# Transposed x laid out by tile, a first token tile in halves, set-up work moved behind the first rotation

### What is the reference?

```python
def _trunk(x, pos, past, norm_a, w_in_a, lam_a, subln_a, w_out_a, ...):
    h = _rmsnorm(x, norm_a[l])                       # 1024 wide
    q, k, v, g = jnp.split(h @ w_in_a[l], [A_QK, 2 * A_QK, 2 * A_QK + A_WIDTH], axis=-1)
    q, k = _rope(q, pos), _rope(k, pos)              # 16 parts of 64 each
    lam = exp(sum(lq[0] * lq[1])) - exp(sum(lq[2] * lq[3])) + lam_init
    o = _attend(...)                                 # softmax(q1 k1) - lam * softmax(q2 k2), times v
    o = _rmsnorm(o, subln_a[l]) * (1.0 - lam_init)
    x = x + (o * silu(g)) @ w_out_a[l]
    ...                                              # shared latent K/V, then layer 1, final norm
```

### What does the change do?

Four things, all at the start of layer 0. The host lays out x transposed tile by tile, so that a partition's row of a tile is one stretch of 4 KB in place of eight of 512 bytes; the first tile is loaded and split in two halves, the second half's split standing behind the first weight piece's. VectorE's set-up (lambda, gain, masks) moves from ahead of step 0 to the end of step 0, and ScalarE's two exponentials of it to the end of its step 0. The squares of x, and the token factors and scaled rotation tables made from them, come in the step that uses them, and not one or two steps ahead. TensorE does the rest of unit 1's projection before it turns unit 0, and the seven loads of rotation tables become one.

```diff
             def load_xT(p):
                 at = rows(p)
-                wait(sp, x_lo, p - 1)
-                sp.dma_start(xraw[:, p % 2, :, :], dram["xT"][:, at].rearrange("(k p) n -> p k n", p=P)).then_inc(xT_loaded[p % 2], 16)
+                wait(sp, x_lo, p if p >= 2 else 0)
+                sp.dma_start(xraw[:, p % 2, :, :], dram["xT"][at, :].rearrange("p (k n) -> p k n", k=KC)).then_inc(xT_loaded[p % 2], 16)
+
+            def load_first_xT():
+                for half, loaded in enumerate((xT_loaded[0], x0_loaded)):
+                    sp.dma_start(xraw[:, 0, 4 * half:4 * half + 4, :], dram["xT"][rows(0), 512 * half:512 * half + 512]
+                                 .rearrange("p (k n) -> p k n", k=4)).then_inc(loaded, 16)
...
             def prologue():
-                load_xT(0)
                 sp.dma_start(ga[:], dram["norm_a"]).then_inc(ga_loaded, 16)
+                load_first_xT()
                 sp.dma_start(consts["small"][:], dram["small"]).then_inc(ga_loaded, 16)
...
-                for p, t in enumerate(role.tiles[1:], 1):
-                    sp.dma_start(cs[:, p, :], dram["cs"][:, t * 96:(t + 1) * 96]).then_inc(cs_loaded, 16)
+                t = role.tiles[1]
+                sp.dma_start(cs[:, 1:N, :], dram["cs"][:, t * 96:(t + N - 1) * 96].rearrange("p (t n) -> p t n", n=96)).then_inc(cs_loaded, 16)
...
             def project(c, part):
                 for kc in part:
-                    if c < N and kc == 0:
-                        pe.wait_ge(x_lo, c + 1)
+                    if c == 0 and kc in (0, 4):
+                        pe.wait_ge(x_lo, 1 + kc // 4)
+                    elif c < N and kc == 0:
+                        pe.wait_ge(x_lo, c + 2)
...
                     project(1, range(0, 4))
                     first = 4
                 elif c == 1:
-                    first = 4
+                    project(1, range(4, KC))
...
-                if proj:
+                if proj and c != 1:
                     project(c, range(first, cut))
...
+            def split_first_x(half):                     # ScalarE; VectorE's is the same with the subtraction
+                act.wait_ge((xT_loaded[0], x0_loaded)[half], 16)
+                part = slice(4 * half, 4 * half + 4)
+                act.activation(xTh[:, part, 0:P], xraw[:, 0, part, :], ACT.Copy).then_inc(x_hi, 1)
...
             def prepare(c, proj):
-                if c + 2 < N:
-                    square_x(c + 2)
...
                 if mid:
                     exps(c - 1, 1)
-
-            split_x(0)
+                if c >= 1 and c + 1 < N:
+                    square_x(c + 1)
+                if c == 0:
+                    act.wait_ge(lam_step, 2)
+                    for j in range(2):
+                        act.activation(lams[:, 2 + j:3 + j], lams[:, j:j + 1], ACT.Exp).then_inc(lam_exp, 1)
+
+            split_first_x(0)
             act.wait_ge(ga_loaded, 32)
             for n in range(ITEMS):
                 split_item(n)
+                if n == 0:
+                    split_first_x(1)
...
-            act.wait_ge(lam_step, 2)
-            for j in range(2):
-                act.activation(lams[:, 2 + j:3 + j], lams[:, j:j + 1], ACT.Exp).then_inc(lam_exp, 1)
             run_steps(step)
...
                 if proj:                                 # VectorE, the rotation of unit c
                     t = c % N
+                    if 1 <= c < N:
+                        scale_rotation(c)
...
                 if c + 2 < N:
                     split_x(c + 2)
-                if c + 1 < N:
-                    scale_rotation(c + 1)
                 if proj and role.sample:
                     for n in items_in(c):
                         split_item(n)
+                if c == 0:
+                    prepare_gains()
+                    prepare_masks()
...
-            prepare_gains()
-            dve.wait_ge(masks_loaded, 48 if role.shared else 32)
-            ...                                          # the four lines of masks that prepare_masks() now holds
             run_steps(step)
...
-                if c + 1 < N:                            # GpSimd, behind the rotation's sums
-                    token_factor(c + 1)
+                if 1 <= c < N:
+                    token_factor(c)
...
+def by_tile(x):
+    return np.ascontiguousarray(x.reshape(TILES, P, KC, P).transpose(0, 3, 2, 1).reshape(TOK, D))
```

More of the change, by code:

```diff
@@ L195, in layer_a_heads @@
         squared, cchain, coef_ready, og_ready = sem("a_squared"), sem("a_cchain"), sem("a_coef_ready"), sem("a_og_ready")
+        x0_loaded = sem("a_x0_loaded")
         xT_loaded, xin_loaded = ([sem(f"a_{n}_loaded{j}") for j in range(2)] for n in ("xT", "xin"))
@@ L415, in step @@
                     turn_a(c - 2, 1)
-                if proj and cut < KC:
+                if proj and c != 1 and cut < KC:
                     project(c, range(cut, KC))
@@ L556, in split_x, with split_first_x @@
             def split_x(p):
-                dve.wait_ge(x_hi, p + 1)
+                dve.wait_ge(x_hi, p + 2)
                 dve.tensor_tensor(xTl[:, :, p * P:(p + 1) * P], xraw[:, p % 2, :, :], f32(xTh[:, :, p * P:(p + 1) * P]),
                                   ALU.subtract).then_inc(x_lo, 1)
+            def split_first_x(half):
+                dve.wait_ge(x_hi, half + 1)
+                part = slice(4 * half, 4 * half + 4)
+                dve.tensor_tensor(xTl[:, part, 0:P], xraw[:, 0, part, :], f32(xTh[:, part, 0:P]), ALU.subtract).then_inc(x_lo, 1)
             def scale_rotation(p):
@@ L565, in scale_rotation @@
                 else:
-                    dve.wait_ge(cs_loaded, 16 * (N - 1))
+                    dve.wait_ge(cs_loaded, 16)
                 dve.wait_ge(r_ready, p + 1)
@@ L583, in prepare_gains, with prepare_masks @@
                 dve.tensor_scalar(sub[:], sub[:], 0.5 * (1.0 - LAM_INIT), None, ALU.mult).then_inc(setup, 1)
+            def prepare_masks():
+                dve.wait_ge(masks_loaded, 48 if role.shared else 32)
+                own_mask = P if role.shared else 0
+                dve.tensor_copy(consts["mask_q"][:, 0:2 * P], masks[:, 0:2 * P])
+                dve.tensor_copy(consts["mask_q"][:, 2 * P:3 * P].rearrange("p (c n) -> p c n", c=role.copies),
+                                masks[:, own_mask:own_mask + role.rows].unsqueeze(1).to_broadcast([P, role.copies, role.rows]))
+                dve.tensor_copy(consts["mask_k"][:, 0:MASK_K], masks[:, 2 * P:]).then_inc(masks_ready, 1)
+                for mp, (_, other) in enumerate(halves):
+                    dve.tensor_scalar(ql[other, mp, :], ident[other, :], 0.0, None, ALU.mult)
             def maximum(m, mp):
@@ L1782, in tables @@
             "block_add": np.zeros((P, P), f), "small": np.tile(np.array([[-0.5, EPS]], f), (P, 1)), "cs": np.ascontiguousarray(cs)}
+def by_tile(x):
+    import numpy as np
+    return np.ascontiguousarray(x.reshape(TILES, P, KC, P).transpose(0, 3, 2, 1).reshape(TOK, D))
 def own_rows_first(arrays, core):
@@ L1790, in own_rows_first @@
     if copies == 1:
-        return arrays
+        return {**arrays, "xT": by_tile(arrays["x"])}
     tile, rows = max(OWN[core]), P // copies
@@ L1803, in own_rows_first @@
     cs[:, tile, :] = cs[order, tile, :]
-    return {**arrays, "block_add": np.outer(chunk == 0, chunk == 1).astype(np.float32) * np.float32(-1e30), "x": arrays["x"][tokens], "xT": np.ascontiguousarray(arrays["xT"][:, tokens]), "mask_q": mq, "mask_k": mk,
+    return {**arrays, "block_add": np.outer(chunk == 0, chunk == 1).astype(np.float32) * np.float32(-1e30), "x": arrays["x"][tokens], "xT": by_tile(arrays["x"][tokens]), "mask_q": mq, "mask_k": mk,
             "cs": cs.reshape(P, TILES * 96)}
@@ L1819 @@
     arrays["x"] = np.concatenate([n["x_prompt"].reshape(1024, D), n["x_sample"].reshape(P, D)])
-    arrays["xT"] = arrays["x"].T
     arrays["w_in_a"] = n["w_in_a"][0].reshape(KC, P, 4, HEADS, P).transpose(3, 0, 1, 2, 4).reshape(HEADS * D, 512)
@@ L1849 @@
     dram = {k: nc.dram_tensor(f"in_{k}", a.shape, mybir.dt.from_np(a.dtype), kind="ExternalInput").ap()
-            for k, a in arrays.items()}
+            for k, a in own_rows_first(arrays, 0).items()}
     dram["core"] = nc.dram_tensor("in_core", (1, 1), I32, kind="ExternalInput").ap()
```

### What did one profiled run look like?

One profiled execution on the slowest core, in us unless ns is written; L12 is line 12 of the kernel. 1 busy time (PEld: TensorE's weight loads), 2 busy tenths in 40 slices (PEclk: granted clock), 3 DMA queues, 4 the chain that ended last, 5 costly groups with the idle time before them and its releaser, 6 DMA issues. The chain is left out here.

```text
span 849.4 us, 12644 instructions; the slowest of 8 cores (679.2 to 849.4 us)
## 1 busy us (share of the span) xinstructions
PE 767.5 (90%) x4004; PEld 628.8 (74%) x4004; DVE 513.3 (60%) x1249; ACT 455.0 (54%) x1299; POOL 255.9 (30%) x530
## 2 busy tenths in 40 slices
PE   4699999999999999999999999984999996786875
PEld 3578888888888888888888888864788876664662
DVE  3588767767757767767776776762443433357413
ACT  4677656656666656665765565652332322347332
POOL 0254434434444434444434434431000001210000
PEclk9899999999999999999999999997899998799788
DMA  7751111111111111111111111102534216346300
GB/s 218 232 170 45 41 35 45 38 48 37 49 32 47 37 35 45 50 36 47 32 41 44 47 38 31 48 29 86 153 106 115 60 47 193 112 126 197 113 19 21
DMA packets 55495, 62.57 MB, mean 74 GB/s; under 512 B 7104, under 2 KB 39872, under 8 KB 55424
## 3 DMA queue, kind: packets, MB, share of 16 engines
q1 hardware_dynamic: 55424, 61.71, 24.7%
HBM read 55.63 MB, written 6.06 MB: 73 GB/s over the span
## 5 line engine op out<-in xcount | busy, mean ns | idle before, releaser
L111 PE MATMUL core_a_pj<-core_wide_h,core_a_xTh 128*128 128x512 f32 x512 | 215.3, 421 | 12.0 <-DVE core_wide_l L548 10.6
L112 PE MATMUL core_a_pj<-core_wide_l,core_a_xTh 128*128 128x512 f32 x512 | 203.8, 398 | 0.0
L113 PE MATMUL core_a_pj<-core_wide_h,core_a_xTl 128*128 128x512 f32 x512 | 203.7, 398 | 0.0
L483 ACT ACTIVATE core_a_p<-core_a_sc,core_a_nmax 128x256 f32<-128x256 f32 (+7 forms) x128 | 94.8, 742 | 73.2 <-DVE core_a_nmax L597 69.8
L111 PEld LDWEIGHTS core_a_pj<-core_wide_h,core_a_xTh 128*128 128x128 f32 x512 | 97.6, 191 | 30.5 <-issue 10.6
L113 PEld LDWEIGHTS core_a_pj<-core_wide_h,core_a_xTl 128*128 128x128 f32 x512 | 97.1, 190 | 23.8
L112 PEld LDWEIGHTS core_a_pj<-core_wide_l,core_a_xTh 128*128 128x128 f32 x512 | 97.9, 191 | 17.7
L698 POOL TENSOR_TENSOR core_a_roped<-core_a_xcos,core_a_xsin 128x128 f32<-128x128 f32 x128 | 82.9, 667 | 74.0 <-DVE core_a_xsin L644 74.0
L469 ACT ACTIVATE core_a_aT<-core_a_tr 128x512 f32<-128x512 f32 (+2 forms) x96 | 47.2, 492 | 106.9 <-PE core_a_tr L375 106.9
L597 DVE TENSOR_REDUCE core_a_nmax<-core_a_sc 128x1 f32<-128x256 f32 (+7 forms) x128 | 97.0, 758 | 4.4
L390 PE MATMUL core_a_o<-core_a_v,core_a_aT 128*128 128x128 f32 x576 | 77.4, 280 | 0.5 <-ACT core_a_aT L469 0.4
(11 more groups left out here) (190 smaller groups left out, 1381.4 us busy)
## 6 DMA issues: line engine op xcount, KB each, us to landing
core_a_raw<-in_w_in_a SPq DMA_DIRECT2D x64, 256.0 KB, 2.8
core_p_raw<-in_w_b SPq DMA_DIRECT2D x24, 192.0 KB, 3.0
core_a_xraw<-in_xT SPq DMA_DIRECT2D x8, 512.0 KB, 4.5
core_oin<-in_x SPq DMA_DIRECT2D x8, 512.0 KB, 5.4
scratch_o<-core_a_og SPq DMA_DIRECT2D x64, 64.0 KB, 1.5
core_oin<-scratch_o SPq DMA_DIRECT2D x8, 512.0 KB, 5.4
core_oa_x<-in_x SPq DMA_DIRECT2D x8, 512.0 KB, 4.1
core_w_out_b<-in_w_out_b SPq DMA_DIRECT2D x2, 2048.0 KB, 19.3
```

Source lines behind the costliest of these rows:

```text
L111: pe.matmul(out, stat[0], mov[0], start=first, stop=False)
L112: pe.matmul(out, stat[0], mov[1], start=False, stop=False)
L113: return pe.matmul(out, stat[1], mov[0], start=False, stop=last)
L483: act.activation(dst.rearrange("p (b n) -> p b n", b=len(ch)), sc[:, ch[0][0]:ch[0][0] + len(ch), 0:ch[0][2]], ACT.Exp, bias=nmax[:, mp:mp ...
```

### How fast was the old version?

| | before |
|---|---|
| median of 3 runs | 849.32 us (846.86 to 862.93) |
| the profiled execution's own time | 851.57 us |
| span of the slowest core in it (core 7) | 849.4 us |
| cores 4 to 7 / core 2 / core 3 / cores 0 and 1 | 849.0, 847.9, 845.2, 849.4 / 832.2 / 810.8 / 679.2, 715.6 us |
| TensorE busy over the span of core 7 | 767.5 us (90%) |
| VectorE, ScalarE, GpSimd busy | 513.3, 455.0, 255.9 us |
| loads of x transposed: 8, of 512.0 KB | 4.5 us from issue to landing (median) |
| loads of weight pieces: 64, of 256.0 KB | 2.8 us from issue to landing (median) |
| one split of a whole token tile, first 70 us: ScalarE L447, VectorE L558 | 1050 ns, 1225 ns |
| one split of a weight piece, first 70 us: ScalarE L439, VectorE L548 | 714 ns, 754 ns |

### Faster or slower?

Run time went up by 1.3%.

The changed kernel is slower: 858.8 us against 848.9 us (medians of 14 runs each), ratio 1.013 with a 95% interval of 1.0113 to 1.0147. The profiled execution took 864.09 us, 5.3 us more than the median; its slowest core, core 5, spans 861.7 us.

What follows compares the result with a forecast made beforehand. The prediction took TensorE to bound the kernel, with the change acting only on the first 35 us on cores 4 to 7. First scores 3.7 us sooner gave 849.3 - 3.7 = 845.6 us, predicted as 845.5 us (840.0 to 849.5 us).

Steps and rivals of the forecast that it cites:

- hardly any idle time: TensorE behind the first scores: almost no idle time there, so the 3.7 us gained before them stays.
- one way to a slower end: Tile 2 or lambda late, ScalarE's copies start after 32 us, later squares hold up the first head's rotations: about 851 us.
- The gain ahead of the first scores: First 35 us on cores 4 to 7: first scores 3.7 us sooner than 34.17 us.
- the first matmul 1.5 us sooner: TensorE's start: halved first tile saves half of 1.05 and 1.2 us of splits, and a little of the transfer.
- the rotation freed of the set-up: First rotation follows its projection at once; the rest of unit 1's projection fills most of TensorE's 5.2 us wait.
- the first scores at 30.5 us: TensorE's first scores on cores 4 to 7: at about 30.5 us instead of 34.17 us.
- both first projections before the turn: TensorE, start of layer 0: through with both projections at about 23 us.
- the landing of tile 2 at about 24 us: Load of token tile 2: issued at about 20 us, some 6 us to land, less 2 us.
- the 2 us that the prediction had taken off: Load of token tile 2: landing 2 us sooner through longer rows and an earlier issue.
- its 6 us to land: Load of token tile 2: some 6 us from issue to landing, before the 2 us taken off.
- the chain that the prediction drew up: From tile 2's landing to first scores: splits 2.3 us, lambda 1.2 us, ScalarE's and VectorE's copies and masks 3 us.

### Why was the prediction wrong?

The prediction was 845.5 us (840.0 to 849.5 us); the changed kernel took 858.8 us against 848.9 us before. A unit below is one token tile in one head, eight to a head on cores 4 to 7.

**The main cause.** The kernel got 1.3% slower because the squares of x moved to the end of ScalarE's step: the square of tile c + 1 at the end of step c, in place of that of tile c + 2 earlier in the step, behind its copies of q and k. The kernel before with only this part (squares, token factors and rotation tables late) took 860.1 us against 848.6 us, ratio 1.0125; the changed kernel, with all the other parts as well, has 1.013. With the squares put back, one step earlier and behind the copies of q and k, and factors and tables still late, the changed kernel took 852.3 us. The prediction had priced this part at nothing: it said that behind the first scores TensorE has hardly any idle time, so that a gain made before them stays. That step failed. Low idle time in the kernel before told only that its feeders kept up, not that they would with a step less of lead. From the first softmax of unit 0 to that of unit 7 the changed kernel took 69.7 us in place of 59.6 us: 10.1 us, about as much as the medians differ (858.8 - 848.9 = 9.9 us). Below, the stretch means this time.

**How the late square costs it, first way.** A square frees the buffer that SyncE's next load of x wants. SyncE issues in order, and the weight piece that ScalarE splits in that step is queued behind that load. SyncE's waits for squares grew from 1.7 to 32.3 us on core 5, and ScalarE's waits for weight pieces from 1.7 to 18.5 us; inside the stretch they grew from nothing to 8.8 to 11.5 us by core. One piece was issued at 41.26 us, split at 47.07 us after 4.27 us of standing still, and the copy that TensorE waited for came behind it. Before, the same piece was issued at 35.23 us and split at 43.15 us without a wait. That the wait is at the issuer is also what the Trainium skill states ("DMA: Bandwidth & Descriptors", section "Anatomy of one DMA — SWDGE (gpsimd) path"): DMA engines do not wait on semaphores, the sequencer that issues does. The trace agrees, with those 32.3 us of waits on SyncE's queue. Loading the weight pieces ahead of x won back 4.4 us of the time (858.8 to 854.4 us) and 4.0 us of the stretch.

**Second way.** At the end of a step the square stands ahead of the next step's copies of q and k, which TensorE waits for. With the weight pieces loaded first, in one step 3.07 us passed from a step's last softmax to its last such copy, 2.03 us with the squares put back; the difference is the 1.04 us of the square, and TensorE waited 6.5 us in five steps. Moving the square behind those copies as well, still of the same tile, gave 850.1 us, ratio 1.000 (0.9983 to 1.0018), and 61.4 us for the stretch. This move alone, with x still loaded ahead of the weight pieces, gave 61.2 us for the stretch and 853.7 us: the earlier square also frees the buffer sooner, so both ways go back to the square's place, and the order of the loads then costs 3.6 us of time but nothing in the stretch.

**Not the factors, not the set-up.** In the kernel of 850.1 us token factors and scaled tables are as late as in the changed one, and nothing is lost. The prediction had named one way to a slower end, at about 851 us: ScalarE starts the copies after 32 us, and the later squares hold up the rotations. Its first half came true (copies of k and q from 32.7 to 33.3 us by core). The second did not: from 30 to 110 us VectorE's rotations waited 0.2 to 0.8 us by core for the scaled tables. So the prediction suspected the late squares, but of the wrong path: it looked at what needs their result, and the loss came from the buffer that they hold and from the copies that they stand in front of. With the set-up put back ahead of step 0 the loss stayed (859.4 us).

**The gain ahead of the first scores.** The prediction saw 3.7 us there: the first matmul 1.5 us sooner from the halved first tile, the rotation freed of the set-up, and the first scores at 30.5 us. The rotation did come at 23.5 us in place of 25.9 us, and TensorE did both first projections before the turn, though it was through at 25.1 to 26.5 us by core and not at about 23 us. But the first matmul came no sooner (10.8 to 11.9 us by core against 10.6 to 11.2 us), since it waited for its weight piece, split from 10.20 us on in place of 8.91 us on core 7. The kernel before had shown this: its 10.6 us before the first matmul end on the low part of the weight piece (made by VectorE L548) and not on x, and ScalarE, done with x, had stood still 0.2 to 1.4 us by core until that piece landed. Splitting x in halves could shorten that by little or nothing. And the first scores came at 35.1 to 35.7 us, not sooner than the 34.2 to 36.6 us before. The term that was mis-sized is when ScalarE comes free: the prediction took it from the landing of tile 2 at about 24 us. Tile 2 landed at about 26.3 us (issued at 18.95 us, 7.3 us to land), so the 2 us that the prediction had taken off for longer rows and an earlier issue were 1.3 us, from the issue alone, and its 6 us to land were 7.3 us. And it left out the weight piece of step 0, which ScalarE splits ahead of tile 2 and which was ready only at 28.54 us, behind two loads of x with the DMA engines 98% busy. The split of tile 2 so began at 29.17 us; from there the chain that the prediction drew up (splits, lambda, copies) took 5.95 us (35.12 - 29.17) against its 6.5 us. Two kernels point to both links. With the set-up put back the first scores came at 31.9 to 33.6 us: the set-up, moved to free the rotation, holds up the scores instead. With the weight piece loaded ahead of x they came at 32.9 to 34.9 us, which is less sure, since kernels with the same work up to there differ by as much (33.4 to 36.1 us with the square moved as well).

**What the other parts are worth.** With both losses of the square mended, the layout by tile, the halves, the set-up in step 0, the early projection and the new order of the loads give 1.000 (850.1 us). Beyond the set-up no run shows them apart. Why the stretch stays 1.8 us above that of before (61.4 against 59.6 us) was not followed up.

### What carries over to other kernels?

Before moving an instruction to where its result is needed, ask who waits for the buffer that it frees: on an issuer that works in order, a later release delays every load queued behind the one that wants the buffer, here a weight piece that has nothing to do with it. Within a step, place side work behind the copies that the bottleneck engine waits for, not ahead of them: the same 1.05 us at the end of a step gave 854.4 us, and a few instructions later 850.1 us. A bottleneck engine without idle time says that its feeders keep up now, not how much lead they have; read the lead from the time between issue and use (here 7.9 us for one piece before, of which 5.8 us were needed when it came late).

### What did the runs show of the hardware?

- Rows of 4 KB in place of 512 bytes moved the time from 10.6 to 22.5 us only from 282 to 296 GB/s on core 7, with the DMA engines 96% and 98% busy and other loads in the same queue; one tile of 512 KB took 7.1 us to land with rows of 512 bytes and 7.3 us with rows of 4 KB. The Trainium skill ("DMA: Bandwidth & Descriptors", section "Specifications") gives 512 bytes as enough for the full rate of a transfer; the small step agrees with that.
- In the profiled execution of the changed kernel cores 6 and 7 had a lower granted clock than cores 4 and 5 of the same die: 0.76 and 0.79 from 40 to 60 us and 0.81 and 0.80 from 60 to 80 us, against 1.00 and 0.91, then 1.00 and 1.00. On core 7 it was 0.81 in every 4 us from 64 to 88 us, between the two levels of 1.2 and 2.4 GHz. TensorE had stood still 8.3 to 10.4 us before its first scores on all four cores. The rows of core 7, then of core 5 (stretch, length, busy time of PE, PEld, DVE, ACT, POOL, granted clock, DMA share, GB/s):

```profile
40.00:60.00 20.00, 17.05 (x70) 13.73 (x69) 13.17 (x37) 12.32 (x37) 6.78 (x16) 0.79 0.43 136
60.00:80.00 20.00, 18.79 (x85) 15.66 (x84) 13.88 (x36) 12.58 (x37) 9.26 (x20) 0.80 0.46 126
```

```profile
40.00:60.00 20.00, 15.66 (x69) 12.48 (x68) 12.54 (x35) 11.29 (x34) 6.68 (x16) 0.91 0.46 134
60.00:80.00 20.00, 15.29 (x79) 11.97 (x79) 14.04 (x35) 12.27 (x37) 8.26 (x20) 1.00 0.43 127
```

  Between the marks of unit 0 and unit 7 TensorE was busy 65.3 us on each of cores 6 and 7 and waited 5.1 and 4.2 us; on cores 4 and 5 it was busy 59.6 and 60.7 us and waited 8.6 and 10.1 us. Before, it was busy 56.9 to 58.4 us and waited 0.6 to 3.4 us. The time between the marks grew on all four cores, by 8.6 to 11.2 us: by these busy times slower matmuls on cores 6 and 7 fill time that cores 4 and 5 spend waiting. The clock is not what made the changed kernel slower: the kernel before with squares, factors and tables late took 70.0 us between these marks at granted clocks of 0.94 to 0.98.
